# A decoder block on eight cores: paired strided attention, turnings inside weight chunks, four more raw places in the MLP

## The chip, the cores and the metric

The program runs on the 8 cores of one Trainium2 chip, each core doing the whole layer for its own 128 tokens. The metric is device time in microseconds of the slowest core; before the change it is 408.02 us (median of 3 runs, 407.83 to 408.65). The cores exchange nothing, so each core's span is its own and the largest one counts.

## The reference, cut to what matters

```python
h = rmsnorm(x)
[q/k/v of 3 dilation groups | q/k/v of sliding-window GQA | 2 gates] = h @ w_in
A = dilated_attention(...)      # (window, dilation) = (128,1), (512,4), (2048,16); 8 heads of 64
B = banded_attention(...)       # window 128, 8 query heads, 2 kv heads, a sink per head
x += (sigmoid(gA) * (A @ w_a) + sigmoid(gB) * (B @ w_b)) @ w_out
x += cross_attention(rmsnorm(x), rmsnorm(mem))   # 4 heads, 256 memory tokens
x += relu(rmsnorm(x) @ w_1)**2 @ w_2             # 1024 -> 4096 -> 1024
out = rmsnorm(x)
```

All data are float32, D = 1024, SEQ = 1024. Nothing of what is computed changes.

## The kernel before

A core owns 128 queries (every fourth token of half a sequence) and computes keys and values of the 640 tokens near them and of 128 older ones. **Every weight matrix goes through one stream of 85 chunks** of 128 x 2048 float32 (1 MB). SyncE loads chunk c into a place of the raw ring (`load_chunk`, L298), ScalarE copies it into `w_hi` in two halves (`split_hi`, L375), VectorE subtracts to get `w_lo` in two halves (`split_lo`, L736), and TensorE uses it in twelve products of 128 x 512: four k-steps with `w_hi` times the high and the low part of the activations, then four with `w_lo` (`half_panel`, L1186). `w_hi` and `w_lo` have three places each.

The order on every engine is written out by hand and waits on semaphores. Chunks 13 to 20 are keys and values of the two strided groups (K2, K3, V2, V3). Each of them is used twice, for the past and for the own tokens (`pair_chunk`, L1341). Between them stands the sliding-window attention, in four blocks j: `swa_scores`, maximum on VectorE (`swa_max`), exponential on ScalarE (`swa_exp`), division on VectorE (`swa_norm`), a turning of the weights (four 128 x 128 transposes, `swa_turn`), the copy of the turned block by ScalarE (`swa_turned`), the product with the values (`swa_weighted`).

Chunks 21 to 28 are the gates. Among them stands the strided attention with a head u per chunk: `dil_scores` (heads 0 and 1 alone, then pairs 2-3, 4-5, 6-7), `dil_max`, `dil_exp`, `dil_norm`, `dil_turn` (turnings dA of four and dB of two transposes), `dil_turned`, and per pair `dil_weighted`. The normalised memory is turned there too (m0a to m1b), copied into `mem_hi` by ScalarE and `mem_lo` by VectorE (`mem_parts`).

All turnings share two PSUM banks in the order of the list TURNS. A turning waits until ScalarE has copied out the turning two places before it in the list, and, where that one has a low part, until VectorE has made it (`turn`, L1146):

```python
before, split = TURNS[i - 2]
pe.wait_ge(tr_act, i - 1)
if split:
    pe.wait_ge(tr_lo, LOWS[before])
```

In that list sw1 stands two behind k2_0, sw3 two behind k3_0, and d0A and d0B two behind m1a and m1b.

The fixed order of ScalarE about the sliding-window attention is (unchanged by the edit):

```python
turned_k("k2_0"); turned_k("k2_1"); swa_turned(1); swa_exp(2); split_hi(K3 + 3)
swa_turned(2); swa_exp(3); split_hi(V2 + 2); turned_k("k3_0"); turned_k("k3_1"); swa_turned(3)
```

and that of VectorE: `swa_max(2)`, `swa_norm(2)`, `split_lo(K3 + 3)`, two rotations of k3 (`rope`), `swa_max(3)`, `swa_norm(3)`.

The raw ring has ten places, not all of them in use in every stage, since most lie over tensors that are needed at other times. From chunk 35 on it has six (0 to 5), so chunk c waits until `w_lo` of chunk c - 6 is made. The MLP is chunks 53 to 84.

Of the kernel before, what the change touches and what calls it, by code (L numbers as in the profile page):

```python
# [21 lines left out]
F32 = mybir.dt.float32  # L22
F32R = mybir.dt.float32r
# [10 lines left out]
D = 1024  # L34
# [46 lines left out]
RAW_MORE = 35  # L81
RAW_SLOTS = 10
# [11 lines left out]
def raw_slots():  # L94

    extra = {0: [], RAW_QUERY: [8, 9], RAW_GATES: [6, 7], RAW_LESS: [], RAW_MORE: [3, 4, 5]}
    slot, turn, before, last, uses = [], [], [], {}, {}
    for c in range(N_CHUNK):
        if c in extra:

            order, begun = extra[c] + sorted(range(RAW_FIRST), key=lambda s: last.get(s, s)), c
# [45 lines left out]
def hybrid_block(nc, x_turned, x_own, mem, pos, weights, g_mix, g_mem, g_cross, g_mlp, g_final, gate_bias, sink_rows,  # L147
                 dil_mask, swa_mask, freq, identity, out):
    ctx = ExitStack()
    with ctx:  # L150
# [6 lines left out]
        def overlay(name, words, *layouts):  # L157
# [42 lines left out]
        (past_hi, past_lo), (mem_hi,) = overlay(  # L200
            "region_past", 2 * KD * P, [("past_hi", F32R, KD, P), ("past_lo", F32R, KD, P)],
            [("mem_hi", F32R, KD, MEM)])
        (x_sq,), (rope_a, rope_b, rot0, rot1), (mem_lo,) = overlay(
            "region_rope", 2 * D, [("x_sq", F32, NEAR_TOKENS + P)],
            [("rope_a", F32, NCOL), ("rope_b", F32, NCOL), ("rot0", F32, NCOL), ("rot1", F32, NCOL)],
            [("mem_lo", F32R, KD, MEM)])
# [4 lines left out]
        (k1T, v1), (kx, vx), x_feat_near = overlay(  # L211
            "region_near", 2 * NEAR * NCOL, [("k1T", F32, 4, NEAR_TOKENS), ("v1", F32, NEAR, NCOL)],
            [("kx", F32, KD, MEM), ("vx", F32, 2, D)], [(f"x_feat{k}", F32, NEAR_TOKENS) for k in range(4, KD)])
# [8 lines left out]
        raw = raw + raw_query + [raw9]  # L222
# [63 lines left out]
        def _(sy):  # L286
# [6 lines left out]
            def load_chunk(c):  # L293
                before = RAW_BEFORE[c]
                if before is not None:

                    sy.wait_ge(w_lo_v, 2 * (before + 1))
                elif c >= RAW_MORE:  # L298

# [65 lines left out]
        def _(act):  # L365
# [191 lines left out]
            for u in range(8):  # L557
                if u == 0:
                    mem_parts(0)
                    dil_exp(0)  # L560
                    mem_parts(1)
# [5 lines left out]
                if u == 0:  # L567
                    dil_exp(1)
# [152 lines left out]
        def _(dve):  # L721
# [239 lines left out]
            def dil_max(u):  # L961

                dve.wait_ge(ds_done, u + 1 if u < 2 else u // 2 + 2)
# [28 lines left out]

            dil_max(0)
            mem_parts(0)
            dil_norm(0)
            mem_parts(1)
            dil_max(1)
            split_lo(GATE + 2, lambda: dil_norm(1))
            gate_add(1)
# [143 lines left out]
        def _(pe):  # L1143
# [160 lines left out]
            def own_chunk(c, dst, part):  # L1304
                half_panel(c, dst, own_hi, own_lo, part).then_inc(w_used, 1)
# [28 lines left out]
            def pair_chunk(c, banks, part, free=None, signal=False):  # L1334
                for b, (hi, lo) in enumerate(((past_hi, past_lo), (own_hi, own_lo))):
                    if free is not None:
                        pe.wait_ge(*free[b])
# [43 lines left out]
            swa_turn(1)  # L1381
            pair_chunk(K3 + 1, (0, 1), 1)
# [17 lines left out]
            def dil_scores(heads):  # L1400

                if heads[0] < 2:

                    pe.wait_ge(*((smax, 8), (v_out, 14))[heads[0]])
# [46 lines left out]
            dil_scores([0])  # L1451
# [307 lines left out]
```

## Time and profile before

| | |
|---|---|
| median of 3 runs | 408.02 us (407.83 to 408.65) |
| the profiled execution, its own time | 408.98 us |
| its span, slowest core (core 5) | 407.2 us |
| spans of cores 0 to 7 | 406.1, 405.6, 406.7, 405.0, 405.0, 407.2, 406.1, 405.0 us |
| busy, core 5: TensorE / VectorE / ScalarE | 397.0 (97%) / 312.6 (77%) / 271.6 (67%) us |
| DMA | 98.64 MB, mean 242 GB/s |
| waits of ScalarE for raw weights on a DMA, core 5 | 12.2 us in 14 waits |
| stages on core 5 | first keys and values to 106.6; strided keys and values with sliding-window attention to 161.3; gates with strided attention to 204.9; memory, branches, output, cross-attention to 307.7; MLP and end to 407.2 |

TensorE's matmuls are pipelined, so a row's duration is longer than its share: the next row's start tells when TensorE went on. Twelve products of 512 columns that follow each other take 12 x 0.227 = 2.72 us from start to start.

### The profile page before, as it was taken

To read this page: it belongs to the slowest core of one execution; us is meant where nothing else is said; L and a number is where in the kernel's file an instruction comes from. 1 tells how busy PE (TensorE), PEld (TensorE's weight loads), DVE (VectorE), ACT (ScalarE), POOL (GpSimd) and SP (SyncE) were. 2 spreads that over 40 slices of the span, in tenths; PEclk is the share of its full clock that TensorE was granted. 3 is DMA by queue.
4 is the path that set the end of the run, shared out by engine and by line. 5 is a ranking of instruction groups with operands and counts; after the bars stand their busy time and mean duration, and the time that the engine had idled before them with its cause. 6 is when DMAs were issued, how large, how long until landed. Compare 5 with 4: busy or idle time off the path is not lost.

```text
span 407.2 us, 5856 instructions; the slowest of 8 cores (405.0 to 407.2 us)
## 1 busy us (share of the span) xinstructions
PE 397.0 (97%) x2293; PEld 332.3 (82%) x2293; DVE 312.6 (77%) x445; ACT 271.6 (67%) x366; POOL 3.2 (1%) x7
## 2 busy tenths in 40 slices
PE   7999999999999999999999999999999999999993
PEld 3888888988877777777799898989988888888773
DVE  1798867469987847799863889874379988897886
ACT  3783714267656494977792857886569988876872
POOL 0020000000000000000000000000000000000000
PEclk9999999999999999999999999999999999999998
DMA  7999340069995825766579999988548999999931
GB/s 190 336 303 331 117 139 0 2 185 301 296 274 202 293 103 205 208 208 207 208 238 319 343 335 311 310 312 262 170 154 303 307 330 331 344 336 334 344 147 52
DMA packets 17051, 98.64 MB, mean 242 GB/s; under 512 B 2304, under 2 KB 3584, under 8 KB 6144
## 3 DMA queue, kind: packets, MB, share of 16 engines
q1 hardware_dynamic: 16592, 97.55, 73.2%
q10 hardware_dynamic: 432, 0.73, 0.5%
q8 instruction: 18, 0.29, 0.3%
q14 instruction: 9, 0.07, 0.1%
HBM read 97.74 MB, written 0.52 MB: 241 GB/s over the span
## 4 chain that ended last, share of the span: by engine, by line
PE 75%; DVE 10%; DMA 9%; ACT 3%; issue 1%; SPq 0%; DVEq 0%; ACTq 0%
PE bank L1193 12%; PE bank L1200 12%; PE bank L1195 10%; DMA raw<-in_weights 9%; DVE w_lo L741 6%; PE bank L1161 5%; PE bank L1176 5%; PE bank L1177 5%; PE bank L1180 5%; PE bank L1487 2%; PE bank L1489 2%; PE bank L1488 2%; PE bank L1206 2%; PE bank L1239 2%; PE bank L1242 2%; PE bank L1245 2%
## 5 line engine op out<-in xcount | busy, mean ns | idle before, releaser
L741 DVE TENSOR_TENSOR w_lo<-raw,w_hi 128x1024 fp32r<-128x1024 f32 x168 | 197.2, 1221 | 42.4 <-ACT w_hi L381 41.0
L381 ACT ACTIVATE w_hi<-raw 128x1024 fp32r<-128x1024 f32 x168 | 167.9, 1053 | 36.6 <-DMA raw<-in_weights 12.2
L1193 PE MATMUL bank<-w_hi,own_hi 128*128 128x512 f32 x208 | 79.7, 401 | 0.0
L1195 PE MATMUL bank<-w_hi,own_lo 128*128 128x512 f32 x176 | 68.8, 391 | 0.0
L1200 PE MATMUL bank<-w_lo,own_hi 128*128 128x512 f32 x208 | 55.8, 390 | 0.0
L1200 PEld LDWEIGHTS bank<-w_lo,own_hi 128*128 128x128 f32 x208 | 39.0, 188 | 8.3
L1193 PEld LDWEIGHTS bank<-w_hi,own_hi 128*128 128x128 f32 x208 | 38.9, 188 | 8.5 <-issue 1.2
L1195 PEld LDWEIGHTS bank<-w_hi,own_lo 128*128 128x128 f32 x176 | 33.1, 188 | 6.3
L1176 PE MATMUL bank<-w_hi,mem_hi 128*128 128x256 f32 x64 | 18.5, 289 | 0.0
L1487 PE MATMUL bank<-mem_hi,w_hi 128*128 128x256 f32 x64 | 18.4, 287 | 0.0
L869 DVE TENSOR_TENSOR rope_a<-bank,cos_t 128x512 f32<-128x512 f32 (+1 forms) x18 | 10.4, 577 | 10.3 <-PE bank L1180 7.0
L1177 PE MATMUL bank<-w_lo,mem_hi 128*128 128x256 f32 x64 | 18.1, 283 | 0.0
L1489 PE MATMUL bank<-mem_hi,w_lo 128*128 128x256 f32 x64 | 18.1, 283 | 0.0
L1180 PE MATMUL bank<-w_hi,mem_lo 128*128 128x256 f32 x64 | 18.1, 283 | 0.0
L1488 PE MATMUL bank<-mem_lo,w_hi 128*128 128x256 f32 x64 | 18.1, 283 | 0.0
L1633 PE MATMUL bank<-w_hi,hT_hi 128*128 128x512 f32 (+1 forms) x68 | 17.5, 380 | 0.4 <-ACT hT_hi L391 0.4
L1638 PE MATMUL bank<-w_hi,hT_lo 128*128 128x512 f32 (+1 forms) x68 | 17.5, 378 | 0.3 <-DVE hT_lo L789 0.3
L1642 PE MATMUL bank<-w_lo,hT_hi 128*128 128x512 f32 (+1 forms) x68 | 17.3, 377 | 0.0
L391 ACT ACTIVATE pT<-bank 128x512 f32<-128x512 f32 (+1 forms) x20 | 9.4, 514 | 10.7 <-PE bank L1161 10.7
L1193 PE MATMUL bank<-w_hi,act_hi 128*128 128x512 f32 x40 | 15.8, 394 | 0.0
L1176 PE MATMUL bank<-w_hi,act_hi 128*128 128x256 f32 (+1 forms) x50 | 15.7, 313 | 0.0
L1195 PE MATMUL bank<-w_hi,act_lo 128*128 128x512 f32 x40 | 15.6, 390 | 0.0
(210 smaller groups left out, 684.2 us busy)
## 6 DMA issues: line engine op xcount, KB each, us to landing
raw<-in_weights SPq DMA_DIRECT2D x84, 1024.0 KB, 9.8
x_feat<-in_x_turned SPq DMA_DIRECT2D x8, 320.0 KB, 10.7
gates<-in_gate_bias SPq DMA_DIRECT2D x1, 1024.0 KB, 9.9
raw<-in_weights SPq DMA_DIRECT2D x1, 768.0 KB, 9.0
past_raw<-in_x_turned SPq DMA_DIRECT2D x1, 512.0 KB, 14.2
gain<-in_g_mem SPq DMA_DIRECT2D x1, 512.0 KB, 11.3
gain<-in_g_cross SPq DMA_DIRECT2D x1, 512.0 KB, 13.8
mem_tile<-in_mem SPq DMA_DIRECT2D x1, 512.0 KB, 15.4
```

Of the source, the lines that this page charges most:

```text
L381: act.activation(w_hi_t[c % W_RING][:, cols], raw[RAW_SLOT[c]][:, cols], ACT.Copy).then_inc(w_hi, 1)
L741: dve.tensor_tensor(w_lo_t[c % W_RING][:, cols], raw[RAW_SLOT[c]][:, cols], w_hi_t[c % W_RING][:, cols].bitcast(F32), ALU.subtract).then_i ...
L1161: ins = pe.transpose(b[:, n * P:n * P + P], src, ident[:, :])
L1176: pe.matmul(dst, hi, whi, start=first, stop=False)
L1177: pe.matmul(dst, hi, wlo, start=False, stop=False)
L1180: return pe.matmul(dst, lo, whi, start=False, stop=last)
L1193: pe.matmul(dst, hi[:, 4 * part + k, :], whi, start=part == 0 and k == 0, stop=False)
L1195: pe.matmul(dst, lo[:, 4 * part + k, :], whi, start=False, stop=False)
L1200: ins = pe.matmul(dst, hi[:, 4 * part + k, :], rows(c, k)[1], start=False, stop=low_ready is None and part == 1 and k == 3)
L1487: pe.matmul(dst, whi[:, cols], mem_hi[:, k, :], start=k == 0, stop=False)
L1488: pe.matmul(dst, whi[:, cols], mem_lo[:, k, :], start=False, stop=False)
L1489: ins = pe.matmul(dst, wlo[:, cols], mem_hi[:, k, :], start=False, stop=k == KD - 1)
```

## The change

1. **Strided attention in pairs from the first.** `dil_scores([0, 1])` replaces `dil_scores([0])` and `dil_scores([1])`. It stands inside the first gate chunk, after its first k-step (two products), behind the turnings m0a and m0b. `dil_max(1)`, `dil_exp(1)` and `dil_norm(1)` now stand right behind those of head 0, and `mem_parts(1)` behind all of them, on ScalarE and VectorE alike.
2. **Turnings inside weight chunks.** `dil_turn(u)` for even u moves from ahead of chunk GATE + u + 1 to behind its first k-step. `swa_turn(1)` moves from ahead of chunk K3 + 1 to its middle, between the past and the own half.
3. **Four more raw places (10 to 13)**, over `past_hi`/`mem_hi`, the rotation's scratch/`mem_lo` and `kx`/`vx`, in use from chunk 57: chunks 57 and 58 wait until the last memory-value chunk is used, 59 and 60 until the last product of cross-attention, and all later ones for `w_lo` of chunk c - 10.

```diff
--- before.py
+++ after.py
@@ -78,8 +78,8 @@
 W_RING = 3
 RAW_FIRST = 3
 RAW_QUERY, RAW_GATES, RAW_LESS = 5, 10, 19
-RAW_MORE = 35
-RAW_SLOTS = 10
+RAW_MORE, RAW_MLP = 35, 57
+RAW_SLOTS = 14
 
 
 def w1_chunk(i, part):
@@ -93,12 +93,13 @@
 
 def raw_slots():
 
-    extra = {0: [], RAW_QUERY: [8, 9], RAW_GATES: [6, 7], RAW_LESS: [], RAW_MORE: [3, 4, 5]}
+    extra = {0: [], RAW_QUERY: [8, 9], RAW_GATES: [6, 7], RAW_LESS: [], RAW_MORE: [3, 4, 5], RAW_MLP: [10, 11, 12, 13]}
+    kept = {RAW_MLP: [3, 4, 5]}
     slot, turn, before, last, uses = [], [], [], {}, {}
     for c in range(N_CHUNK):
         if c in extra:
 
-            order, begun = extra[c] + sorted(range(RAW_FIRST), key=lambda s: last.get(s, s)), c
+            order, begun = extra[c] + sorted([*range(RAW_FIRST), *kept.get(c, [])], key=lambda s: last.get(s, s)), c
         s = order[(c - begun) % len(order)]
         slot.append(s)
         before.append(last.get(s))
@@ -197,20 +198,21 @@
         raw = raw + raw_extra
         _, hT_hi, hT_lo = hidden_t
         own_hi, own_lo = sb("own_hi", KD, P, dt=F32R), sb("own_lo", KD, P, dt=F32R)
-        (past_hi, past_lo), (mem_hi,) = overlay(
+        (past_hi, past_lo), (mem_hi,), raw_past = overlay(
             "region_past", 2 * KD * P, [("past_hi", F32R, KD, P), ("past_lo", F32R, KD, P)],
-            [("mem_hi", F32R, KD, MEM)])
-        (x_sq,), (rope_a, rope_b, rot0, rot1), (mem_lo,) = overlay(
+            [("mem_hi", F32R, KD, MEM)], [("raw10", F32, CW)])
+        (x_sq,), (rope_a, rope_b, rot0, rot1), (mem_lo,), raw_rope = overlay(
             "region_rope", 2 * D, [("x_sq", F32, NEAR_TOKENS + P)],
             [("rope_a", F32, NCOL), ("rope_b", F32, NCOL), ("rot0", F32, NCOL), ("rot1", F32, NCOL)],
-            [("mem_lo", F32R, KD, MEM)])
+            [("mem_lo", F32R, KD, MEM)], [("raw11", F32, CW)])
         rot = [rot0, rot1]
         (zeros,), (mem_tile,), (ks_rot,), (x_res,) = overlay(
             "region_x", D, [("zeros", F32, P + WARM_COLS)], [("mem_tile", F32, D)], [("ks_rot", F32, NEAR, P)],
             [("x_res", F32, D)])
-        (k1T, v1), (kx, vx), x_feat_near = overlay(
+        (k1T, v1), (kx, vx), x_feat_near, raw_near = overlay(
             "region_near", 2 * NEAR * NCOL, [("k1T", F32, 4, NEAR_TOKENS), ("v1", F32, NEAR, NCOL)],
-            [("kx", F32, KD, MEM), ("vx", F32, 2, D)], [(f"x_feat{k}", F32, NEAR_TOKENS) for k in range(4, KD)])
+            [("kx", F32, KD, MEM), ("vx", F32, 2, D)], [(f"x_feat{k}", F32, NEAR_TOKENS) for k in range(4, KD)],
+            [("raw12", F32, CW), ("raw13", F32, CW)])
         (ksT, vs), (qxT,) = overlay(
             "region_swa", 2 * NEAR_TOKENS, [("ksT", F32, NEAR_TOKENS), ("vs", F32, NEAR, P)], [("qxT", F32, KD, P)])
         (sp, pT), (xp, xpT), (hid,), x_feat, (ang, turns_), (_, raw9) = overlay(
@@ -219,7 +221,7 @@
             [("hid", F32, 2, NCOL)], [(f"x_feat{i}", F32, NEAR_TOKENS) for i in range(4)],
             [("ang", F32, TILES, 32), ("turns_", F32, TILES, 32)], [("pad_s", F32, NCOL), ("raw9", F32, CW)])
         x_feat = x_feat + x_feat_near
-        raw = raw + raw_query + [raw9]
+        raw = raw + raw_query + [raw9] + raw_past + raw_rope + raw_near
 
         bank = [ctx.enter_context(nc.psum_tensor(f"bank{b}", [P, NCOL], F32)) for b in range(8)]
         o_bank = bank[3]
@@ -295,6 +297,12 @@
                 if before is not None:
 
                     sy.wait_ge(w_lo_v, 2 * (before + 1))
+                elif c >= RAW_MLP + 2:
+
+                    sy.wait_ge(xpv, 2)
+                elif c >= RAW_MLP:
+
+                    sy.wait_ge(w_used, VX[XH - 1] + 1)
                 elif c >= RAW_MORE:
 
                     sy.wait_ge(dpv, PAIRS)
@@ -558,14 +566,13 @@
                 if u == 0:
                     mem_parts(0)
                     dil_exp(0)
+                    dil_exp(1)
                     mem_parts(1)
                 split_hi(GATE + u + 2)
                 if u and u % 2 == 0:
                     dil_exp(u)
                     dil_exp(u + 1)
                 dil_turned(u)
-                if u == 0:
-                    dil_exp(1)
 
             def mem_key(i):
                 act.wait_ge(w_used, KX[i] + 1)
@@ -960,7 +967,7 @@
 
             def dil_max(u):
 
-                dve.wait_ge(ds_done, u + 1 if u < 2 else u // 2 + 2)
+                dve.wait_ge(ds_done, u // 2 + 1)
 
                 dve.wait_ge(tr_done, TURN[f"d{u - 2}B" if u >= 2 else "sw3"] + 1)
                 for b, (n, w0, w) in enumerate(((0, 0, 2 * WIN), (1, 2 * WIN, WIN))):
@@ -990,13 +997,13 @@
                 dve.scalar_tensor_tensor(out=g, in0=bank[0][:, :], scalar=rs[:, OWN:OWN + 1], in1=g, op0=ALU.mult,
                                          op1=ALU.add).then_inc(gate_read, 1)
 
+            mem_parts(0)
             dil_max(0)
-            mem_parts(0)
+            dil_max(1)
             dil_norm(0)
+            dil_norm(1)
             mem_parts(1)
-            dil_max(1)
-            split_lo(GATE + 2, lambda: dil_norm(1))
-            gate_add(1)
+            split_lo(GATE + 2, lambda: gate_add(1))
             split_lo(GATE + 3)
             for u in range(1, 8):
                 if u > 1:
@@ -1301,8 +1308,8 @@
                     near_key(t + 3)
 
 
-            def own_chunk(c, dst, part):
-                half_panel(c, dst, own_hi, own_lo, part).then_inc(w_used, 1)
+            def own_chunk(c, dst, part, between=None):
+                half_panel(c, dst, own_hi, own_lo, part, between, 1).then_inc(w_used, 1)
 
             def rotated(name, turn_no):
                 pe.wait_ge(rot_done, ROPE[name] + 1)
@@ -1331,8 +1338,10 @@
             rotated("q1", 7)
 
 
-            def pair_chunk(c, banks, part, free=None, signal=False):
+            def pair_chunk(c, banks, part, free=None, between=None):
                 for b, (hi, lo) in enumerate(((past_hi, past_lo), (own_hi, own_lo))):
+                    if b and between is not None:
+                        between()
                     if free is not None:
                         pe.wait_ge(*free[b])
                     ins = half_panel(c, bank[banks[b]][:, :], hi, lo, part)
@@ -1378,8 +1387,7 @@
             rotated("k2_1", 10)
             swa_scores(2)
             swa_weighted(0)
-            swa_turn(1)
-            pair_chunk(K3 + 1, (0, 1), 1)
+            pair_chunk(K3 + 1, (0, 1), 1, between=lambda: swa_turn(1))
             swa_scores(3)
             swa_turn(2)
             swa_weighted(1)
@@ -1399,9 +1407,10 @@
 
             def dil_scores(heads):
 
-                if heads[0] < 2:
-
-                    pe.wait_ge(*((smax, 8), (v_out, 14))[heads[0]])
+                if heads[0] == 0:
+
+                    pe.wait_ge(smax, 8)
+                    pe.wait_ge(v_out, 14)
                     pe.wait_ge(tr_act, TURN["k3_1"] + 1)
                 else:
 
@@ -1448,24 +1457,23 @@
                                         pT[:, u % 2, base:base + last - first], start=False, stop=t == NEAR - 1)
                 ins.then_inc(dpv, 1)
 
-            dil_scores([0])
             for b in range(2):
                 norm_turn(f"m0{'ab'[b]}", xn[0], b, XN_M[0])
-            for u in range(2 * PAIRS):
+            for u in range(0, 2 * PAIRS, 2):
                 if u == 0:
                     pe.wait_ge(v_out, 12)
-                elif u % 2 == 0:
+                else:
                     pe.wait_ge(gate_read, u // 2)
-                own_chunk(GATE + u, bank[0][:, :], u % 2)
+                own_chunk(GATE + u, bank[0][:, :], 0, (lambda: dil_scores([0, 1])) if u == 0 else None)
                 if u == 0:
                     for b in range(2):
                         norm_turn(f"m1{'ab'[b]}", xn[1], b, XN_M[1])
-                    dil_scores([1])
-                elif u % 2 == 0:
+                else:
                     dil_weighted(u // 2 - 1)
-                dil_turn(u)
-                if u % 2 and u < 7:
-                    dil_scores([u + 1, u + 2])
+                own_chunk(GATE + u + 1, bank[0][:, :], 1, lambda: dil_turn(u))
+                dil_turn(u + 1)
+                if u < 6:
+                    dil_scores([u + 2, u + 3])
 
 
             def mem_free(n):
```

TensorE at chunk K3 + 1 (16), before: `ksT,qsT` are scores of block 2, `pT,vs` the product of block 0, `ident,sp` the turning sw1.

```order
L1352 MATMUL bank<-ksT,qsT 128x256 [waits smax]
L1352 MATMUL bank<-ksT,qsT 128x256
L1365 MATMUL bank<-pT,vs 64x128 [waits tr_act]
L1365 MATMUL bank<-pT,vs 64x128 x3
L1161 MATMUL bank<-ident,sp 128x128 [waits tr_act,snorm]
L1161 MATMUL bank<-ident,sp 128x128 x3
L1193 MATMUL bank<-w_hi,past_hi 128x512 [waits w_hi]
```

TensorE at the middle of the same chunk, now:

```order
L1207 MATMUL bank<-w_lo,past_hi 128x512 [waits w_lo_v]
L1207 MATMUL bank<-w_lo,past_hi 128x512
L1168 MATMUL bank<-ident,sp 128x128 [waits tr_act,snorm]
L1168 MATMUL bank<-ident,sp 128x128 x3
L1200 MATMUL bank<-w_hi,own_hi 128x512 [waits w_hi]
```

The turning sw1 moved behind the twelve products of the past half.

TensorE at the second gate chunk (22), before: `ident,xn_both` is the turning m1b, `k2T,qT` to `k1T,qT` the scores of head 1, `ident,sp` the turnings d0A and d0B.

```order
L1161 MATMUL bank<-ident,xn_both 128x128 x3
L1413 MATMUL bank<-k2T,qT 128x256 [waits tr_act,v_out]
L1413 MATMUL bank<-k3T,qT 128x256
L1419 MATMUL bank<-k1T,qT 32x256 x4
L1161 MATMUL bank<-ident,sp 128x128 [waits tr_lo,tr_act,dnorm]
L1161 MATMUL bank<-ident,sp 128x128 x3
L1161 MATMUL bank<-ident,sp 128x128 [waits tr_lo,tr_act]
L1161 MATMUL bank<-ident,sp 128x128
L1193 MATMUL bank<-w_hi,own_hi 128x512 [waits w_hi]
```

The same place now:

```order
L1168 MATMUL bank<-ident,xn_both 128x128 x3
L1200 MATMUL bank<-w_hi,own_hi 128x512 [waits w_hi]
L1202 MATMUL bank<-w_hi,own_lo 128x512
L1168 MATMUL bank<-ident,sp 128x128 [waits tr_lo,tr_act,dnorm]
L1168 MATMUL bank<-ident,sp 128x128 x3
L1168 MATMUL bank<-ident,sp 128x128 [waits tr_lo,tr_act]
L1168 MATMUL bank<-ident,sp 128x128
L1200 MATMUL bank<-w_hi,own_hi 128x512
```

The scores are gone from between m1b and d0A, and two products stand there.

VectorE at the start of the strided attention, now (`mem_lo` is `mem_parts`, `sp,mx_d` and `mx_d` are `dil_max`, `den_d` and `sp,den_d` are `dil_norm`):

```order
L796 TENSOR_TENSOR mem_lo<-bank,mem_hi 128x4x128 [waits tr_act] x2
L975 ISA sp,mx_d<-bank,dmask 128x512 [waits tr_done,ds_done]
L975 ISA mx_d 128x1
L975 ISA sp,mx_d<-bank,dmask 128x256
L975 ISA mx_d 128x1
L978 TENSOR_SCALAR neg_d<-mx_d 128x1 [waits dmax]
L975 ISA sp,mx_d<-bank,dmask 128x512 [waits tr_done,ds_done]
```

What follows there, up to the low part of the second half of the memory:

```order
L978 TENSOR_SCALAR neg_d<-mx_d 128x1 [waits dmax]
L984 RECIPROCAL den_d<-den_d 128x1 [waits dexp]
L985 TENSOR_SCALAR sp<-sp,den_d 128x768 [waits dv]
L984 RECIPROCAL den_d<-den_d 128x1 [waits dexp]
L985 TENSOR_SCALAR sp<-sp,den_d 128x768 [waits dv]
L796 TENSOR_TENSOR mem_lo<-bank,mem_hi 128x4x128 [waits tr_act] x2
L748 TENSOR_TENSOR w_lo<-raw,w_hi 128x1024 [waits w_hi]
```

The second `mem_lo` stood ahead of the second head's maximum before, and now stands behind both divisions.

## Rows read from the trace of the kernel before

The columns of a timeline are start us, us, engine, line, operation, out<-in, shapes and count; those of a stretch are its bounds, its length, the busy us of TensorE, its weight loads, VectorE, ScalarE and GpSimd, the granted clock, the DMA share and GB/s.

**Rows 1.** Spans and granted TensorE clock of the cores: the slowest one
```profile
core 5: 407.2 us, clock 0.996
```

**Rows 2.** Stretches of the slowest core: busy time, granted clock, DMA share, GB/s
```profile
344.00:384.00 40.00, 39.56 (x180) 32.44 (x179) 34.15 (x31) 32.40 (x37) 0.00 (x0) 1.00 1.00 341
```

**Rows 3.** TensorE timeline, MLP: two rows of core 1, then two of core 5
```profile
319.41 0.60 PE L1161 MATMUL bank<-ident,hid 128*128 128x128 f32 x4
...
398.60 0.64 PE L1642 MATMUL bank<-w_lo,hT_hi 128*128 128x256 f32 x4
...
319.46 0.60 PE L1161 MATMUL bank<-ident,hid 128*128 128x128 f32 x4
...
399.98 0.64 PE L1642 MATMUL bank<-w_lo,hT_hi 128*128 128x256 f32 x4
```

**Rows 4.** TensorE timeline of core 5, sliding-window attention
```profile
127.21 0.66 PE L1365 MATMUL bank<-pT,vs 128*64 128x128 f32 x8
...
128.51 0.63 PE L1161 MATMUL bank<-ident,sp 128*128 128x128 f32 x4 [0.64 <-ACT k2T L391]
...
143.53 0.66 PE L1161 MATMUL bank<-ident,sp 128*128 128x128 f32 x4
```

**Rows 5.** ScalarE timeline of core 5, sliding-window attention
```profile
127.79 1.05 ACT L391 ACTIVATE k2T<-bank 128x512 f32<-128x512 f32 x2
...
129.17 0.60 ACT L391 ACTIVATE pT<-bank 128x512 f32<-128x512 f32 x1 [0.32 <-PE bank L1161]
...
130.33 0.51 ACT L494 ACTIVATE sp<-sp,neg_s 128x257 f32<-128x257 f32 x1 [0.56 <-DVE neg_s L916]
...
139.82 0.51 ACT L494 ACTIVATE sp<-sp,neg_s 128x257 f32<-128x257 f32 x1 [3.29 <-DVE neg_s L916]
...
142.72 1.05 ACT L391 ACTIVATE k3T<-bank 128x512 f32<-128x512 f32 x2
```

**Rows 6.** VectorE timeline of core 5, sliding-window attention
```profile
132.41 2.36 DVE L741 TENSOR_TENSOR w_lo<-raw,w_hi 128x1024 fp32r<-128x1024 f32 x2
```

**Rows 7.** TensorE timeline of core 5, strided attention
```profile
161.32 0.70 PE L1413 MATMUL bank<-k2T,qT 64*128 64x256 f32 x2
...
166.63 1.03 PE L1161 MATMUL bank<-ident,xn_both 128*128 128x128 f32 x8
...
167.59 0.70 PE L1413 MATMUL bank<-k2T,qT 64*128 64x256 f32 x2
...
169.22 0.88 PE L1161 MATMUL bank<-ident,sp 128*128 128x128 f32 x6
...
172.82 0.87 PE L1161 MATMUL bank<-ident,sp 128*128 128x128 f32 x6
...
173.63 0.70 PE L1413 MATMUL bank<-k2T,qT 64*128 64x256 f32 x4
...
175.29 0.50 PE L1193 MATMUL bank<-w_hi,own_hi 128*128 128x512 f32 x1
...
178.23 1.09 PE L1440 MATMUL bank<-pT,v 128*64 128x128 f32 x16
...
180.02 0.88 PE L1161 MATMUL bank<-ident,sp 128*128 128x128 f32 x6
...
183.48 0.82 PE L1161 MATMUL bank<-ident,sp 128*128 128x128 f32 x6
...
199.28 1.09 PE L1440 MATMUL bank<-pT,v 128*64 128x128 f32 x16
...
200.86 0.87 PE L1161 MATMUL bank<-ident,sp 128*128 128x128 f32 x6
```

**Rows 8.** VectorE timeline of core 5, strided attention
```profile
167.90 1.29 DVE L789 TENSOR_TENSOR mem_lo<-bank,mem_hi 128x512 fp32r<-128x512 f32 x2
...
176.75 0.69 DVE L968 CUSTOM_DVE_ANT_0 sp<-bank,dmask 128x512 f32<-128x512 f32 x1
...
181.06 1.22 DVE L741 TENSOR_TENSOR w_lo<-raw,w_hi 128x1024 fp32r<-128x1024 f32 x1
```

## The prediction

> **What bounds the kernel now.** I read the cores first: core 5 is the slowest, 407.2 us at a granted clock of 0.996 [rows 1], so nothing is to be had from the clock. Then the stretches: in the MLP TensorE is busy 39.56 of 40.00 us while the DMA queues stand at a share of 1.00 with 341 GB/s [rows 2]. TensorE is the bound, and the DMA is close behind it. A 1.05 MB chunk takes 3.07 us at 341 GB/s; TensorE uses one in 12 x 0.227 = 2.72 us, 2.84 with its share of the turnings. So the MLP lives on chunks loaded ahead, and runs short of them near its end.
>
> How short differs by core, and the TensorE timeline tells it. From the first turning of the hidden layer to the last group of products core 1 takes 398.60 - 319.41 = 79.19 us and core 5 takes 399.98 - 319.46 = 80.52 [rows 3]. **Core 5 loses 1.33 us there**; core 1 is what the stage costs unhindered.
>
> In the attention stages TensorE's row starts follow each other closely, so I looked for rows that start late, and at what ScalarE and VectorE do then. One stands out: the turning sw1 starts at 128.51, 1.30 us after the eight products that began at 127.21, with ScalarE's copy k2T as releaser [rows 4]. The same eight take 0.59 elsewhere (my reading of the gap: 0.64 us of wait by the row, 0.71 with the restart).
>
> **Sliding-window attention.** The turning sw1 moves behind the twelve products of the past half. Removed: the wait of 0.71. Added: one more change between 64-wide work and products, about 0.14 by the best case of the entries below. TensorE would be ahead by 0.57.
>
> But what is queued behind sw1 on ScalarE? Its copy pT (129.17), then the exponential of block 2 (130.33), in this order [rows 5]. The turning now starts at 127.80 + 2.94 (twelve products after 64-wide work: 175.29 to 178.23 [rows 7]) = 130.74 instead of 128.51. The copy follows 129.17 - 128.51 = 0.66 later, at 131.40; the exponential after another 0.50, at 131.90, where it was at 130.33: **1.57 us later**. What follows is a tight chain: VectorE's division, its split of a chunk from 132.41 on [rows 6], two rotations and the maximum of block 3 without a break, ScalarE's exponential of block 3 at 139.82, a split, the copy k3T at 142.72 [rows 5]. It moves by 1.57 as a whole, and k3_0, the first of the two copies, ends at 142.72 + 0.52 + 1.57 = 144.81. The turning sw3 stands two behind k3_0 and has to wait for it. It began at 143.53 [rows 4] and would now come at 142.96; with the copy it starts at 144.86. That is a wait of 1.90, and net 144.86 - 143.53 = **+1.33 us** on TensorE. Bounds: -0.71 if ScalarE's chain has slack that I don't see, +1.6 if all of the shift arrives. VectorE and ScalarE idle before the next stage, so the shift isn't added again.
>
> **Start of the strided attention.** From the first scores to the end of the first pair's TensorE needed 175.29 - 161.32 = 13.97 us [rows 7]. A single head's scores cost 169.22 - 167.59 = 1.63, a pair's 175.29 - 173.63 = 1.66, so **pairing takes out 1.6**. Now, from the end of chunk 20 as zero: turnings m0 0.96 (as m1: 167.59 - 166.63); two products 0.54; scores of the pair 1.66; ten products 2.49; turnings m1 0.96, to 6.61; two products, to 7.15. VectorE starts the two maxima 0.13 after the scores, at 3.29. Both heads' maxima and divisions hold it from 176.75 to 181.06 = 4.31 [rows 8], to 7.60, and `mem_lo` of m1 only follows then: 1.29 for both [rows 8], m1a at 8.25, m1b at 8.89. The turnings d0A and d0B need them. d0A waits from 7.15 to about 8.3, and d0B until 8.95, so both end at 9.2 instead of 7.96 (0.81 for turnings after products: 172.82 to 173.63 [rows 7]). **A new wait of 1.24.** Ten products 2.38, turning of head 1 0.81, scores of the next pair 1.66: 14.05 against 13.97. The pairing is given back: **+0.1**. Bounds: -1.2 without the wait; +0.8 if ScalarE's copies of m1, which stand behind both exponentials, also come later than I place them.
>
> **The three later pairs.** For u = 2, 4, 6 the turning moves behind two products. Before: turning and twelve products 183.48 - 180.02 = 3.46 [rows 7]. Now: 2.72 of products, entry after the 64-wide `dil_weighted` 0.22 (2.94 - 2.72), and 0.84 for the turning and its restart (the 0.74 of before, with an estimated 0.1 because it follows products): 3.78, or +0.32 each. The move gives something back once: at 180.02 the turning began 1.79 after the weighted products of 178.23, where 199.28 to 200.86 took 1.58 [rows 7], so 0.21 of waiting for the division is covered. 3 x 0.32 - 0.21 = **+0.75**. Bounds: -0.2, if the places cost nothing, to +1.2 with a turning's restart on top.
>
> The Trainium skill ("TensorEngine Tiling (Array Packing)", Key Properties) has it that changing the tiling mode drains TensorE, and changing tiles within a mode does not. Products and transposes are both 128 x 128, so by that rule moving a transpose among products costs no drain, and this term would be -0.2. The rows at 175.29 and 178.23 do show 0.22 at a change from 64-wide work, as the rule wants; but it is paid before and now, and whether the transposes hid a part of it before is open. It is a rival below.
>
> **The four raw places.** Chunk 57 went when `w_lo` of chunk 51 was made; now it goes when the last memory values are done, some 4 us earlier, and the queue keeps four more chunks ahead: 4 x 2.84 = 11 us of cover against a lag of 0.23 x 28 = 6.4 us over the MLP. Core 5's 1.33 goes. TensorE's floor of 79.19 stays, and nothing beyond is to be won. SyncE's queue has nothing behind these waits but later chunks, which need the same places. Bounds: 0 to -1.33.
>
> **Sum.** For the profiled execution: 408.98 + 1.33 + 0.1 + 0.75 - 1.33 = 409.8. This execution lies 0.96 above the median of 408.02, so ordinary runs probably lose less to the DMA. Without that loss core 5 has 407.2 - 1.33 = 405.87 of span, and 1.78 lies around the span (408.98 - 407.2): 407.65, of which the median leaves 0.37 to win. 408.02 - 0.37 + 2.18 = 409.8 again. I predict **409.8 us**. A measurement of this kernel can tell about 0.2%, 0.8 us.
>
> **Rivals.**
> - *No new waits (faster).* ScalarE has 2.5 us of idling between the copies of k2 and sw1 now; were its next exponential and the low parts of m1 to start no later than TensorE's turning needs them, sw3 wouldn't wait and d0 wouldn't either: 409.8 - 1.90 - 1.24 = 406.7. It decides at 143.0 us: the k3_0 copy must have ended by then. For it: sw1's own wait of 0.71 does go, and the DMA loss may be larger in other runs. Against it: the in-order chain of rows 5 and 6 has no gap. 0.15.
> - *One of the two waits comes, the other not.* 409.8 - 1.24 = 408.6, or 409.8 - 1.90 = 407.9. 0.17.
> - *Moved turnings are free*, as the Trainium skill's rule on tiling modes would have it: 409.8 - 0.96 = 408.8. 0.15.
> - *The four places do nothing*, because a queue at a share of 1.00 can't deliver more, and only their waits are new: 409.8 + 0.4 = 410.2. The 4 us earlier start speaks against it. 0.05.
> - The forecast, between 409.0 and 410.7 by the bounds of its terms: 0.48.
>
> Slower by over 0.2% (above 408.8) is the forecast, the fourth case and half of the third: 0.62. Within 0.2% are the second case and most of the rest: 0.21. Faster (below 407.2): 0.17. The range of 8 in 10 leaves out the faster case and what lies above: 407.2 to 410.8.
>
> **What would show it.** In the profile after: the turning sw3 about 1.3 us later than before, with ScalarE's k3T copy as releaser; a wait of about 1.2 at the first turnings d0, with VectorE's `mem_lo` as releaser; 0.3 more for each later pair; the MLP of core 5 as long as that of core 1, and ScalarE's 12.2 us of waits for raw weights nearly gone. If sw3 starts at 143.0, the first step is wrong, and the time falls to no change or below it.

## The result

The changed kernel takes **410.06 us** against 408.02, in ratio 1.0044 with a 95% interval of 1.003 to 1.0058: slower. The prediction said 409.8. The number was met by luck: a cost of about 1.3 us was missing from its sum, and 0.8 us too much stood in it for the strided attention. In some executions of these kernels two or more cores of a die are granted a lower clock and the time is about 20 us longer or more; all times and ratios here leave them out.

The page of the changed kernel (slowest core, here core 1) reads as follows: span, first line of busy times, the granted clock in 40 slices, and the chain that ended last.

```profile
span 408.2 us, 5855 instructions; the slowest of 8 cores (406.5 to 408.2 us)
...
PE 397.4 (97%) x2293; PEld 333.2 (82%) x2293; DVE 312.3 (77%) x445; ACT 271.6 (67%) x366; POOL 2.7 (1%) x7
...
PEclk9999999999999989999999999999999999999998
...
PE 94%; DVE 3%; ACT 2%; issue 1%; POOL 0%; DVEq 0%; POOLq 0%
```

TensorE has become nearly the whole of the chain, 94%, where 75% and a DMA share of 9% stood before. The clock row has an 8 in its fifteenth slice, where the kernel before had a 9. The cores:

```profile
core 0: 407.2 us, clock 0.992
...
core 1: 408.2 us, clock 0.992
...
core 2: 406.7 us, clock 0.995
...
core 5: 406.8 us, clock 0.995
```

Cores 0 and 1 stand at 0.992, core 5 at 0.995, about where it was before [rows 1]. Core 5's span is 0.4 us shorter than before, core 1's 2.6 longer.

**Sliding-window attention.** TensorE of core 1, in answer to [rows 4]:

```profile
127.17 0.66 PE L1374 MATMUL bank<-pT,vs 128*64 128x128 f32 x8
...
130.63 0.60 PE L1168 MATMUL bank<-ident,sp 128*128 128x128 f32 x4
...
142.30 0.66 PE L1374 MATMUL bank<-pT,vs 128*64 128x128 f32 x8
...
144.85 0.63 PE L1168 MATMUL bank<-ident,sp 128*128 128x128 f32 x4 [1.89 <-ACT k3T L399]
```

The eight products of 127.17 are followed by a chunk at once (the wait for k2T is gone), sw1 comes at 130.63, and sw3 waits 1.89 us for the copy of k3T. ScalarE shows why, in answer to [rows 5]:

```profile
127.77 1.06 ACT L399 ACTIVATE k2T<-bank 128x512 f32<-128x512 f32 x2
...
131.26 0.60 ACT L399 ACTIVATE pT<-bank 128x512 f32<-128x512 f32 x1 [2.44 <-PE bank L1168]
...
131.76 0.50 ACT L502 ACTIVATE sp<-sp,neg_s 128x257 f32<-128x257 f32 x1
...
141.23 0.51 ACT L502 ACTIVATE sp<-sp,neg_s 128x257 f32<-128x257 f32 x1 [5.33 <-DVE neg_s L923]
...
144.13 1.06 ACT L399 ACTIVATE k3T<-bank 128x512 f32<-128x512 f32 x2
```

The copy of sw1 is 2.1 later than it was (131.26 against 129.17), the exponential of block 2 follows it directly at 131.76 instead of 130.33, and the exponential of block 3 and the copy of k3 carry the same 1.4 us on (the two cores reach their first past product within 0.04 us of each other). From the first product with the past tokens to the end of chunk 20 an undisturbed core took 54.7 us before (core 5: 106.60 to 161.32) and takes 55.96 now: +1.25. On cores 0 and 1 it is 57.56. Their extra 1.6 us is a lower clock, in the stretch that begins with the end of the wait (columns as in [rows 2]; a core's own heading stands above its row):

```profile
core 1: us, PE busy (x) PEld busy (x) DVE busy (x) ACT busy (x) POOL busy (x), PEclk, DMA share, GB/s
144.80:152.50 7.70, 7.65 (x30) 5.99 (x30) 3.31 (x4) 5.65 (x9) 0.00 (x0) 0.78 0.39 136
...
core 2: us, PE busy (x) PEld busy (x) DVE busy (x) ACT busy (x) POOL busy (x), PEclk, DMA share, GB/s
144.80:152.50 7.70, 7.64 (x40) 6.09 (x41) 3.32 (x4) 7.15 (x11) 0.00 (x0) 1.00 0.34 136
```

Core 2 waited as long and kept 1.00. Core 1 was granted 0.78 on average: part of the stretch at 1.2 GHz instead of 2.4. The products of core 1 show the fall. They follow each other every 0.23 us up to 146.01 and every 0.43 us then, so the clock fell only after the wait had ended and TensorE was at work again:

```profile
146.35 0.63 PE L1200 MATMUL bank<-w_hi,past_hi 128*128 128x512 f32 x1
146.78 0.63 PE L1202 MATMUL bank<-w_hi,past_lo 128*128 128x512 f32 x1
```

In slices of 1 us its granted clock is 1.00 through the wait and up to 146, 0.50 from 147 to 149, and 1.00 again from 150.

**Strided attention.** In answer to [rows 7] and [rows 8], TensorE and then VectorE of core 1:

```profile
164.12 1.03 PE L1168 MATMUL bank<-ident,xn_both 128*128 128x128 f32 x8
...
169.63 1.04 PE L1168 MATMUL bank<-ident,xn_both 128*128 128x128 f32 x8
...
172.55 1.01 PE L1168 MATMUL bank<-ident,sp 128*128 128x128 f32 x6 [1.42 <-DVE mem_lo L796]
...
176.46 0.70 PE L1422 MATMUL bank<-k2T,qT 64*128 64x256 f32 x4
...
178.12 0.50 PE L1200 MATMUL bank<-w_hi,own_hi 128*128 128x512 f32 x1
...
181.06 1.09 PE L1449 MATMUL bank<-pT,v 128*64 128x128 f32 x16
```

```profile
171.18 0.62 DVE L985 TENSOR_SCALAR sp<-sp,den_d 128x768 f32<-128x768 f32 x1
...
171.72 1.28 DVE L796 TENSOR_TENSOR mem_lo<-bank,mem_hi 128x512 fp32r<-128x512 f32 x2
```

From the end of chunk 20 (164.12) to the end of the scores of heads 2 and 3 (178.12) it takes 14.00 us, before 13.97. `d0` waits for `mem_lo`, which begins at 171.72, right behind the division of head 1. From the end of chunk 20 to the memory keys every core takes 43.66 us (43.59 to 43.66 before).

**MLP.** In answer to [rows 3] and [rows 2], the first hidden turning and the last group of core 1, and the stretch:

```profile
322.32 0.49 PE L1168 MATMUL bank<-ident,hid 128*128 128x128 f32 x3
...
401.50 0.64 PE L1650 MATMUL bank<-w_lo,hT_hi 128*128 128x256 f32 x4
...
344.00:384.00 40.00, 40.00 (x186) 33.11 (x185) 34.45 (x33) 34.12 (x41) 0.00 (x0) 1.00 0.99 343
```

401.50 - 322.32 = 79.18, and the other seven cores have 79.18 or 79.19 as well. Before, five of eight were above that, core 5 with 80.52. ScalarE's waits for raw weights on a DMA behind the start (L389) are 2.1 us in 2 waits on core 1.

### The profile page after: what moved, and what is told of

Read it like the earlier page. It is cut to its first block, busy times and chain, and to the rows that moved or that the text cites. A ratio compares the mean times of both kernels' runs of the same rounds, so it can differ in the third digit from the quotient of the medians.

```text
span 408.2 us, 5855 instructions; the slowest of 8 cores (406.5 to 408.2 us)
## 1 busy us (share of the span) xinstructions
PE 397.4 (97%) x2293; PEld 333.2 (82%) x2293; DVE 312.3 (77%) x445; ACT 271.6 (67%) x366; POOL 2.7 (1%) x7
## 4 chain that ended last, share of the span: by engine, by line
PE 94%; DVE 3%; ACT 2%; issue 1%; POOL 0%; DVEq 0%; POOLq 0%
PE bank L1200 15%; PE bank L1207 15%; PE bank L1202 13%; PE bank L1168 5%; PE bank L1183 5%; PE bank L1184 5%; PE bank L1187 4%; PE bank L1650 4%; PE bank L1641 4%; PE bank L1646 4%; PE bank L1495 2%; PE bank L1496 2%; PE bank L1497 2%; PE bank L1213 2%; PE bank L1227 2%; PE bank L1246 2%
## 5 line engine op out<-in xcount | busy, mean ns | idle before, releaser
L389 ACT ACTIVATE w_hi<-raw 128x1024 fp32r<-128x1024 f32 x168 | 167.8, 1053 | 30.2 <-PE bank L1207 9.0
```

Of the source, the lines that this page charges most:

```text
L389: act.activation(w_hi_t[c % W_RING][:, cols], raw[RAW_SLOT[c]][:, cols], ACT.Copy).then_inc(w_hi, 1)
```

## The experiments

Ratios are to the kernel before, run on the same chip beside it. "Past stage" is from the first past product to the end of chunk 20 (54.7 before), "strided stage" from there to the memory keys (43.6 before). e1, e2, e3 and e5 ran on one chip, e4, e6, e7 and e8 on a second, e9 and e10 on a third. The kernel before took 408.0 us beside the change (six executions) and 408.6, 408.5 and 408.8 on these three; the record does not show why. So ratios of different rows carry this difference, up to 0.2%, and the times are given beside them where it matters.

| | past stage | strided stage | ratio | interval |
|---|---|---|---|---|
| the change | 55.96; 57.56 with a clock loss | 43.66 | 1.0044 | 1.003 to 1.0058 |
| e1, sw1 back | 54.61 | 43.66 | 0.9966 | 0.9953 to 0.9978 |
| e2, wait filled | 55.96 | 43.65 | 1.0001 | 0.9992 to 1.0009 |
| e3, places only | 54.70 | 43.6 | 0.9971 | 0.996 to 0.9982 |
| e4, strided part only | 54.59 | 43.66 | 1.0005 | 0.9995 to 1.0016 |
| e5, sw1 only | 56.04; 57.64 with a clock loss | 43.6 | 1.0054 | 1.0036 to 1.0071 |
| e6, exponential first | 54.50 | 43.65 | 0.9971 | 0.9961 to 0.9982 |
| e7, and m1 ahead | 54.50 | 42.85 | 0.9951 | 0.9937 to 0.9966 |
| e8, m1 ahead only | 55.96; 57.58 | 42.86 | not comparable | |
| e9, turnings back | 54.62 | 44.02 | 0.9976 | 0.9965 to 0.9987 |
| e10, and k3 ahead | 54.03 | 42.85 | 0.9935 | 0.992 to 0.995 |

### Which part costs: e1, e3, e4, e5

e1 is the change with one piece undone:

```diff
-            pair_chunk(K3 + 1, (0, 1), 1, between=lambda: swa_turn(1))
+            swa_turn(1)
+            pair_chunk(K3 + 1, (0, 1), 1)
```

> The changed kernel with the turning sw1 back ahead of chunk K3 + 1. Theory A (the turning in the chunk holds up ScalarE's chain, and the wait of 1.89 us before sw3 also drops the clock on some cores): the sw3 wait is gone, k3T copies at about 142.7, sw3 at about 143.5, every core at a granted clock of 0.994 or more, spans about 405.5, time 407.4 to 407.9, ratio to the kernel before 0.998 to 1.000. Theory B (the clock drops because of something else in the change, such as the wait of 1.6 us before d0): only 1.2 us come back, some cores still at 0.992, time about 408.8, ratio about 1.002. Theory C (the moved turnings of the strided attention are what costs): time stays near 410.

Theory A holds: spans 404.8 to 405.5 in the profiled execution, no core under 0.995 in any of six, 407.46 us. The ratio came out under the range that A gave, since the kernel before took 408.6 us beside it and not 408.0.

e3 is the kernel before with the four places alone (the ring's table, the four overlays, the two waits in `load_chunk`).

```diff
-    extra = {0: [], RAW_QUERY: [8, 9], RAW_GATES: [6, 7], RAW_LESS: [], RAW_MORE: [3, 4, 5]}
+    extra = {0: [], RAW_QUERY: [8, 9], RAW_GATES: [6, 7], RAW_LESS: [], RAW_MORE: [3, 4, 5], RAW_MLP: [10, 11, 12, 13]}
+    kept = {RAW_MLP: [3, 4, 5]}
```

> The kernel before with the four more raw places alone. Theory A (they only remove what single cores lose to the DMA near the end): from the first hidden turning to the last group 79.2 us on every core, slowest span 405.9 to 406.2, time 407.4 to 408.0, ratio 0.9985 to 1.000. Theory B (deeper loading collides with something, or the DMA at full share delivers no more): 79.2 not reached on all cores, ratio 1.000 to 1.002.

All eight cores have 79.18 or 79.19, and 407.54 us lies in A's range. The ratio doesn't: on this chip the places are worth 0.29% or 1.2 us (interval 0.7 to 1.6), as the kernel before has a median of 408.6 us here. Its ordinary runs lose here about what core 5 did in the profiled execution. Against the 408.02 of the comparison with the change, 407.54 is only 0.5 us less.

e4 is the strided part alone, that is e1 with the places out of use:

```diff
-    extra = {0: [], RAW_QUERY: [8, 9], RAW_GATES: [6, 7], RAW_LESS: [], RAW_MORE: [3, 4, 5], RAW_MLP: [10, 11, 12, 13]}
+    extra = {0: [], RAW_QUERY: [8, 9], RAW_GATES: [6, 7], RAW_LESS: [], RAW_MORE: [3, 4, 5]}
```

> The kernel before with the strided attention's change alone (sw1 in its old place, the four places out of use). Theory A (pairing is given back by the wait before d0A, and moved turnings cost nothing because the drain is paid at the change to 64-wide work only): from the end of chunk 20 to the memory keys 43.6 to 43.7 us as before (43.6), time 407.9 to 408.3, ratio 0.9995 to 1.001. Theory B (each moved turning costs 0.3, as predicted): 44.3 to 44.5, ratio 1.002. Theory C (the wait before d0A, 1.6 us, lowers the clock on some cores): cores at 0.992, time up by 1 to 1.5.

43.66 and a ratio of 1.0005 whose interval holds 1: A, though the time of 408.77 us lies above A's range, with 408.47 for the kernel before beside it. The wait before d0A did not cost clock: one core in nine executions stood at 0.993 or below, and one in thirteen of the kernel before beside them.

e5 moves sw1 alone:

```diff
-            swa_turn(1)
-            pair_chunk(K3 + 1, (0, 1), 1)
+            pair_chunk(K3 + 1, (0, 1), 1, between=lambda: swa_turn(1))
```

> The kernel before with the turning sw1 moved into chunk K3 + 1 alone. Theory A (sw1's copy and the exponential of block 2 come 1.5 later, k3T's copy with them, sw3 waits 1.9, and cores with a clock drop lose 1.5 more): spans 0.9 to 1.3 us up on undisturbed cores, 2.8 on those with 0.992; time 409.3 to 410.8, ratio 1.003 to 1.007. Theory B (the removed wait of 0.7 counts and the rest is hidden): time 407.4, ratio 0.9985.

1.0054 (410.87 us, from three executions), and four of eight cores at 0.990 to 0.992 in the profiled execution (408.0 to 409.1 us against 405.7 to 407.5). **sw1 is the part that makes the change slower.** The three parts make 0.54 - 0.29 + 0.05 = 0.30%, against 0.44 with an interval of 0.30 to 0.58. Each part is itself known to 0.1 or 0.2% only, and the places were worth more beside e3 than where the change was measured.

### Why sw1 costs: e2 and e6

e2 gives TensorE something to do in the wait; the result is not used, and nothing is left out:

```diff
             swa_weighted(2)
+            pe.wait_ge(smax, 8)
+            for n in range(2):
+                pe.matmul(bank[7][:, :], ident[:, :], dmask[:, 0:NCOL], start=True, stop=True)
             swa_turn(3)
```

> The changed kernel, with two extra products (identity times the mask, 512 columns, result unused) on TensorE between swa_weighted(2) and the turning sw3, where it waits 1.89 us anyway; the outputs are the same. Theory A (idling there lowers the clock of some cores, and this is what the slowest core adds): sw3 still at about 144.9, no core under 0.994, the slowest span 407.0 to 407.3 instead of 408.2, time about 408.9, ratio about 1.002. Theory B (the lower clock has another cause): cores at 0.992 remain and the time stays near 410, ratio 1.0044.

TensorE timeline of core 2, and the stretch behind the wait:

```profile
142.67 0.66 PE L1374 MATMUL bank<-pT,vs 128*64 128x128 f32 x8
...
143.26 1.98 PE L1400 MATMUL bank<-dmask,ident 128*128 128x512 f32 x4
...
145.22 0.63 PE L1168 MATMUL bank<-ident,sp 128*128 128x128 f32 x4
...
145.20:153.00 7.80, 7.80 (x42) 6.21 (x42) 3.28 (x4) 7.26 (x11) 0.00 (x0) 1.00 0.39 134
```

The turning comes no earlier (2.55 us behind the weighted products, as in the change), so the stretch between them has the same length. But the clock stays at 1.00 behind it, and the past stage takes 55.93 to 55.97 us on all eight cores. In eleven executions no core stood at or under 0.993 for the whole run; the change had two to four such cores in each of five, the kernel before beside e2 none in nineteen. The time falls from 410.06 to 408.80 us and the slowest span from 408.2 to 407.0 (medians), as A says: by 1.2 to 1.3 us. (The ratio falls by more, to 1.0001, since the kernel before took 408.6 us here and not 408.0.) It is less than the 1.6 of a single core, since the core that loses clock need not be the one that would end last. That TensorE stood idle there is what lowered the clock, and this is about half of sw1's price, which is 2.6 us from e1 to the change.

e6 leaves TensorE's order as changed and alters ScalarE's:

```diff
-            swa_turned(1)
             swa_exp(2)
             split_hi(K3 + 3)
+            swa_turned(1)
             swa_turned(2)
```

> The changed kernel with ScalarE's order altered: the exponential of block 2 and the split of chunk 18 ahead of the copy of sw1. Theory A (the copy's place in ScalarE's queue is the whole cause): exponential of block 2 back at 130.3, k3T at 142.7, sw3 at about 143.3 after a wait of 0.3 to 0.4, no core at 0.992, spans about 405.3 to 405.8, time 407.2 to 407.7, ratio 0.998 to 0.9995. Theory B (something else than ScalarE's order sets the k3T copy): sw3 stays near 144.9 and the time near 410.

ScalarE of core 5, and sw3 on TensorE in the last row:

```profile
130.64 0.51 ACT L502 ACTIVATE sp<-sp,neg_s 128x257 f32<-128x257 f32 x1 [1.48 <-DVE neg_s L923]
...
133.54 0.57 ACT L399 ACTIVATE pT<-bank 128x512 f32<-128x512 f32 x1
...
143.02 1.05 ACT L399 ACTIVATE k3T<-bank 128x512 f32<-128x512 f32 x2
...
143.74 0.63 PE L1168 MATMUL bank<-ident,sp 128*128 128x128 f32 x4 [0.41 <-ACT k3T L399]
```

The exponential is back at 130.64. That is 23.7 us after the first past product, as in the kernel before; in the change it was 25.2. The copy of sw1 comes three microseconds later than the exponential and harms nobody, k3 is copied at 143.02 and sw3 waits 0.41. No core stood under 0.995 in eight executions, and the time is 407.33 us. Theory A, in time and place: the whole delay came from one copy that stood ahead of the exponential in ScalarE's order. (The ratio of 0.9971 is under A's range, again by the kernel before.) The moved turning itself saves a little: 54.50 against 54.61 in e1, where sw1 stands ahead of the chunk.

### Why pairing gains nothing: e7 and e8

e7 is e6 with `mem_parts(1)` one step further ahead, on both engines:

```diff
                     dil_exp(0)
-                    dil_exp(1)
                     mem_parts(1)
+                    dil_exp(1)
...
             dil_norm(0)
-            dil_norm(1)
             mem_parts(1)
+            dil_norm(1)
```

> As e6_exp2_first, and mem_parts(1) moved ahead of head 1's exponential on ScalarE and ahead of head 1's division on VectorE. Theory A (d0A and d0B wait for the low part of m1 and nothing else): the wait before d0A falls from about 1.6 to 0.5, the first pair's stage from 14.0 to about 13.0, spans about 404.5, time 406.2 to 406.7, ratio 0.9955 to 0.9975. Theory B (head 1's later division or the splits take its place): the stage stays at 13.7 to 14.0, ratio as e6.

TensorE (turning m1, turning d0) and VectorE of core 6:

```profile
166.76 1.04 PE L1168 MATMUL bank<-ident,xn_both 128*128 128x128 f32 x8
...
168.86 1.01 PE L1168 MATMUL bank<-ident,sp 128*128 128x128 f32 x6 [0.60 <-DVE mem_lo L796]
...
168.02 1.29 DVE L796 TENSOR_TENSOR mem_lo<-bank,mem_hi 128x512 fp32r<-128x512 f32 x2 [0.29 <-ACT mem_hi L399]
...
169.62 0.62 DVE L985 TENSOR_SCALAR sp<-sp,den_d 128x768 f32<-128x768 f32 x1
```

d0's wait is 0.60 instead of 1.42, the strided stage 42.85 instead of 43.66: 0.8 of pairing's 1.6 comes through. The low part of m1 still waits for ScalarE's high part (0.29 before 168.02), so not all of it. Head 1's later division holds nobody up. The time is 406.50 us. Theory A, a little less than its 1.0.

e8 is the same edit without e6's. 

> The changed kernel with mem_parts(1) moved ahead as in e7_m1_ahead, ScalarE's order about sw1 as in the change. Theory A: the sw3 wait of 1.9 and the cores at 0.992 stay, the first pair's stage is 1.0 shorter, time about 409.0, ratio 1.002. Theory B (the gain of the earlier low part depends on sw3): no shorter, near 410.

In the trace the strided stage is 42.86 with the sw3 wait in place, so the two are independent, as A has it. Its executions gave no time that can be compared.

### What a moved turning costs: e9

e9 is e1 with the turnings of heads 2, 4 and 6 ahead of their chunks again:

```diff
+                if u:
+                    dil_turn(u)
-                own_chunk(GATE + u + 1, bank[0][:, :], 1, lambda: dil_turn(u))
+                own_chunk(GATE + u + 1, bank[0][:, :], 1, None if u else lambda: dil_turn(u))
```

> As e1_sw1_back (the changed kernel with sw1 in its old place), and the turnings of heads 2, 4 and 6 back ahead of their chunks; head 0's stays inside. Theory A (a restart is paid where the tile shape changes between 64-wide and 128-wide work, and moving a transpose among products adds no such change): from the end of chunk 20 to the memory keys 43.6 to 43.9 us against 43.66, time as e1_sw1_back, 407.3 to 407.7. Theory B (each moved turning costs 0.25 to 0.32 more, the prediction's term): 42.7 to 42.9, time 406.6.

44.02 us, just beyond A's range and on the far side from B; 407.83 us, a little above A's range too. So in this order the three moved turnings do not cost, they *save* 0.37. TensorE of core 6 in e9, from the weighted products to the turning of head 2:

```profile
179.09 1.09 PE L1450 MATMUL bank<-pT,v 128*64 128x128 f32 x16
...
180.01 0.72 PE L1457 MATMUL bank<-pT,v 128*64 128x32 f32 x20
...
181.27 0.87 PE L1168 MATMUL bank<-ident,sp 128*128 128x128 f32 x6 [0.53 <-DVE sp L985]
```

And core 0 in e1, the first of two products, the turning of head 2 behind them, and that of head 3:

```profile
179.59 0.50 PE L1200 MATMUL bank<-w_hi,own_hi 128*128 128x512 f32 x1
...
180.20 0.87 PE L1168 MATMUL bank<-ident,sp 128*128 128x128 f32 x6
...
183.21 0.82 PE L1168 MATMUL bank<-ident,sp 128*128 128x128 f32 x6
```

With the turning ahead it waits 0.53 for its division; inside the chunk two products cover that. In e1 the three groups of two products, turning and ten products take 3.62, 3.55 and 3.54 us from start to start, in e9 the turning and twelve products 3.46, 3.48 and 3.48. So a moved turning costs 0.06 to 0.16, and the covered wait is worth more. In the kernel before the division came earlier and only 0.21 of waiting was there to cover, so against that kernel the three moves came out even.

### A version that beats both: e10

e10 is e7 with the two copies of k3 ahead of the split of chunk 19:

```diff
-            split_hi(V2 + 2)
             for b in range(2):
                 turned_k(f"k3_{b}", k3T, 0, slice(b * P, b * P + P))
+            split_hi(V2 + 2)
```

> As e7_m1_ahead, and ScalarE's two copies of k3 ahead of the split of chunk 19. Theory A (the remaining wait before sw3, 0.5 us, ends with the k3 copy, which only stands behind that split): sw3 starts 0.3 to 0.45 earlier, the end of chunk 20 54.1 to 54.25 after the first past product against 54.50, time 406.1 to 406.3, ratio about 0.994. Theory B (the division of block 3 ends the wait then, or the later split of chunk 19 or the copy of sw3 delays the values): 54.4 or more, the time as e7_m1_ahead or above.

ScalarE, then TensorE, of core 0:

```profile
142.26 1.08 ACT L399 ACTIVATE k3T<-bank 128x512 f32<-128x512 f32 x2 [1.10 <-PE bank L1168]
...
142.59 0.66 PE L1374 MATMUL bank<-pT,vs 128*64 128x128 f32 x8
...
143.18 0.66 PE L1168 MATMUL bank<-ident,sp 128*128 128x128 f32 x4
```

The copy of k3 now waits for its turning and not the other way round, and sw3 follows the weighted products by 0.59, with no wait. The past stage is 54.03, 0.7 shorter than in the kernel before, and the ratio 0.9935 (405.97 us): faster than the kernel before and than the change. The past stage, the time and the ratio all came out slightly better than A's figures. TensorE's order is the one that made the change slower; what differs is the order on ScalarE and VectorE. How much of the gain e10 would keep with sw1 ahead of its chunk was not run.

## Why the prediction was right, and where it wasn't

- **What bounds the kernel, and the 1.33 us of core 5**: right. 79.19 was the floor of the MLP, and all cores reach it.
- **Sliding-window attention, +1.33 on TensorE**: right in mechanism and place. sw3 with a wait of 1.90 was predicted and 1.89 found, net +1.25. e1, e5 and e6 show it by itself.
- **What that wait does to the clock**: missing. "Nothing is to be had from the clock" was read from a trace in which TensorE's longest wait in the attention stages was 0.65 us, and that a longer one can lose the clock was not priced. It costs about 1.6 us on two to four of the eight cores, others from execution to execution, and in all five executions of the change the slowest core was one of them: about 1.3 us of the time. The Trainium skill ("TensorE: Matmul & The Clock Gate", Part 1) has it that the array runs at half rate by default and that activity lifts this; e2, which puts activity into the wait and leaves its length, agrees.
- **Start of the strided attention, +0.1**: right. 14.00 us against the 14.05 worked out, with a wait of 1.42 for the 1.24; e7 takes most of the named cause away, and 0.8 us with it.
- **The three later pairs, +0.75**: wrong. It was +0.03 in the change, and the failed step is the 0.32 for each moved turning, which measured 0.06 to 0.16. Two parts of it were too large by 0.1 each. "Entry after the 64-wide `dil_weighted` 0.22" is 0.12 to 0.16 (two products take 0.57 to 0.61 us in e1, where 2 x 0.227 = 0.45); the 0.22 had been read from a group with 64-wide work at both its ends. And the "0.84 for the turning and its restart" is 0.70 to 0.74: 0.57 to 0.63 to the next row, and 0.11 to 0.14 more in the ten products behind it; for the estimated 0.1 there is nothing to be seen. The rival by the rule of the Trainium skill ("TensorEngine Tiling (Array Packing)", Key Properties) had -0.2 here, which was nearer.
- **The four places, -0.37 for ordinary runs**: right in mechanism, open in size. The 407.65 us that it gave as the time without the loss is 407.54 in e3. What they gain depends on what the kernel before loses: 0.5 us against the 408.02, 1.2 against the 408.6 beside e3.

In sum, by times: the places take about 0.6 us (from 408.02 to the 407.46 of e1, which also holds +0.06 for the strided attention), sw3's wait adds 1.3 (408.80 in e2), the clock another 1.3 (410.06). The kernels ran on different chips, so each step can be off by about half a microsecond. Predicted were -0.37, +1.33, nothing for the clock, and +0.85 for the strided attention. The 1.3 missing for the clock was made up by 0.8 too much for the strided attention and some 0.2 too little for the places; that the sum came within 0.3 us of the measured time is luck. Of the tests that the prediction named, sw3, d0, the MLP and ScalarE's waits for raw weights came out as said, and "0.3 more for each later pair" did not.

## What to carry to other kernels

When an operation is moved on one engine, follow the instruction that waits for it on the next engine, and whatever stands behind that one in its order: here one copy of 0.6 us, made to wait, pushed back an exponential, a division, two rotations and another copy, and changing the place of this copy (e6) took away the whole loss. A wait on TensorE like the 1.9 us here is to be priced twice, once for its length and once for the clock behind it, and on eight cores by the unluckiest one. A sum that comes out right says little for its terms; only the parts made alone (e3, e4, e5) showed which of them were.

## What the runs showed of the hardware

- A TensorE idle of 1.9 us was followed by a stretch at lowered clock on two to five of the eight cores in each of eight executions (five of the change, three of e5; told by granted clocks of 0.990 to 0.992 over the run). In the two profiled ones it cost 1.6 us on each of the six cores concerned. On the others the same idle cost its own length only. Waits of 1.4 us before d0 (e1, e4) did not lower it beyond the single cores that the kernel before has too.
- Two products of float32 in that wait, 1.98 us of TensorE's time, kept the clock at 1.00 behind it on every core of the profiled execution, and every core at 0.995 or more over the run in eleven.
- A turning of six 128-wide transposes, moved from ahead of twelve products to between them, costs 0.06 to 0.16 us (e1 against e9). The change to 64-wide work shows in the row that follows a turning: in e1 the six transposes ahead of 64-wide scores take 0.74 us to the next row, those ahead of the 128-wide memory keys 0.57.
